# Memory softmax: the rows' sums taken by ScalarE with the exponentials instead of by VectorE

## What was changed

Each exponential also accumulates its row's sum, and writes it into the column of `den` that VectorE's sum wrote before. VectorE's sum over `px` is left out; the reciprocal and the product stay.

```diff
                     for t in range(NT):
-                        last = nc.scalar.activation(px[:, 2 * h + t], PS[:, 4 + h, t * S:(t + 1) * S], ACT.Exp, scale=1.0 / 16, bias=low[:, 2 * h + t:2 * h + t + 1])
+                        last = nc.scalar.activation(px[:, 2 * h + t], PS[:, 4 + h, t * S:(t + 1) * S], ACT.Exp, scale=1.0 / 16, bias=low[:, 2 * h + t:2 * h + t + 1],
+                                                    accum_out=den[:, 2 * h + t:2 * h + t + 1])
                     last.then_inc(xe_ready, 1)
...
                     dve.wait_ge(xe_ready, XH * l + h + 1)
-                    own(nc.vector.tensor_reduce(den[:, hs], px[:, hs], AX.X, ALU.add))
                     own(nc.vector.reciprocal(den[:, hs], den[:, hs]))
                     TTop(px[:, hs], px[:, hs], bc(den[:, hs], 256), ALU.mult).then_inc(xp_ready, 1)
```

## What the kernel has to compute

```python
def memory_cross_attention(x, mem, wq, wkv, wo):
    bsz, s_len, _ = x.shape                       # 256 rows, D_MODEL = 1024
    q = (x @ wq).reshape(bsz, s_len, X_HEADS, X_HEAD_DIM)       # 4 heads of 256
    kv = (mem @ wkv).reshape(bsz, mem.shape[1], 2, X_HEADS, X_HEAD_DIM)
    k, v = kv[:, :, 0], kv[:, :, 1]
    s = jnp.einsum('bshd,bmhd->bhsm', q, k).astype(jnp.float32) * (X_HEAD_DIM ** -0.5)
    p = jax.nn.softmax(s, axis=-1).astype(v.dtype)
    o = jnp.einsum('bhsm,bmhd->bshd', p, v).reshape(bsz, s_len, D_MODEL)
    return o @ wo
```

## Baseline

| | |
|---|---|
| time, median of 3 runs | 2526.55 us (2523.8 to 2529.41) |
| profiled execution, its own time | 2524.61 us |
| its span | 2522.8 us |
| PE busy | 2392.3 us (95%) |
| DVE busy | 1666.9 us (66%) |
| ACT busy | 1175.7 us (47%) |
| mean granted TensorE clock | 0.983 |

### Profiler output for the unedited kernel

One profiled execution on the slowest core, in us unless ns is written; L12 is line 12 of the kernel. 1 busy time (PEld: TensorE's weight loads), 2 busy tenths in 40 slices (PEclk: granted clock), 3 DMA queues, 4 the chain that ended last, 5 costly groups with the idle time before them and its releaser, 6 DMA issues.

```text
span 2522.8 us, 38725 instructions
## 1 busy us (share of the span) xinstructions
PE 2392.3 (95%) x14259; PEld 1991.8 (79%) x14306; DVE 1666.9 (66%) x2105; ACT 1175.7 (47%) x1433; POOL 101.6 (4%) x82
## 2 busy tenths in 40 slices
PE   9999999999999999999998989999999989999997
PEld 8998887998899888799886768986555776976554
DVE  5666766666666676666643566668888457568887
ACT  5554423443654542344432334447675333447674
POOL 0000041000000013000000000000000000000000
PEclk9999999999999999999999999999999999999998
DMA  6667403566566730366562424568996532569995
GB/s 199 185 182 234 126 1 98 162 189 185 157 185 203 221 92 1 101 184 190 177 193 92 151 92 142 167 215 311 327 338 230 181 109 76 169 216 316 324 340 204
DMA packets 386970, 458.11 MB, mean 182 GB/s; under 512 B 18542, under 2 KB 273170, under 8 KB 386706
## 3 DMA queue, kind: packets, MB, share of 16 engines
q1 hardware_dynamic: 381824, 446.35, 55.5%
q10 hardware_dynamic: 5010, 9.98, 1.2%
HBM read 451.56 MB, written 1.05 MB: 179 GB/s over the span
## 4 chain that ended last, share of the span: by engine, by line
PE 51%; issue 36%; DVE 8%; ACT 2%; POOL 2%; DMA 1%; SPq 0%; DVEq 0%; ACTq 0%; POOLq 0%; PEldq 0%
PE PS L2121 4%; PE PS L2123 4%; PE PS L2122 4%; PE PS L2010 3%; PE PS L2012 3%; PE PS L2011 3%; PE PS L2222 2%; PE PS L2027 2%; PE PS L2224 2%; PE PS L2028 2%; PE PS L2223 2%; PE PS L2029 2%; PE PS L2141 1%; PE PS L2516 1%; DVE wlo L1846 1%
## 5 line engine op out<-in xcount | busy, mean ns | idle before, releaser
L1210 DVE TENSOR_TENSOR wlo<-raw,whi 128x1024 fp32r<-128x1024 f32 x336 | 409.8, 1223 | 294.6 <-ACT whi L754 291.7
L754 ACT ACTIVATE whi<-raw 128x1024 fp32r<-128x1024 f32 x336 | 353.6, 1055 | 355.7 <-PE PS L2012 288.0
L2010 PE MATMUL PS<-xTh,whi 128*128 128x256 f32 x1792 | 508.3, 284 | 6.1 <-DVE xTl L1177 4.1
L2011 PE MATMUL PS<-xTl,whi 128*128 128x256 f32 x1792 | 507.0, 283 | 0.0
L2012 PE MATMUL PS<-xTh,wlo 128*128 128x256 f32 x1792 | 507.0, 283 | 0.0
L2010 PEld LDWEIGHTS PS<-xTh,whi 128*128 128x128 f32 x1792 | 343.5, 192 | 12.5 <-DVE xTl L1177 5.1
L2011 PEld LDWEIGHTS PS<-xTl,whi 128*128 128x128 f32 x1792 | 343.5, 192 | 4.0
L2012 PEld LDWEIGHTS PS<-xTh,wlo 128*128 128x128 f32 x1792 | 343.5, 192 | 0.0
L1846 DVE TENSOR_TENSOR wlo<-raw,whi 128x1024 fp32r<-128x1024 f32 x188 | 221.9, 1220 | 26.9 <-ACT whi L801 26.5
L801 ACT ACTIVATE whi<-raw 128x1024 fp32r<-128x1024 f32 x188 | 190.4, 1052 | 34.6 <-DMA raw<-in_l_e_down_dram 12.1
L2222 PE MATMUL PS<-whi,xTh 128*128 128x416 f32 (+2 forms) x480 | 180.7, 376 | 16.0 <-DVE xTl L1177 5.6
(11 more groups left out here) (492 smaller groups left out, 4508.1 us busy)
## 6 DMA issues: line engine op xcount, KB each, us to landing
raw<-in_l_e_gate_dram SPq DMA_DIRECT2D x128, 512.0 KB, 5.1
raw<-in_l_e_up_dram SPq DMA_DIRECT2D x128, 512.0 KB, 6.0
raw<-in_l_e_down_dram SPq DMA_DIRECT2D x128, 512.0 KB, 4.7
raw<-in_ffn_w_gate_dram SPq DMA_DIRECT2D x88, 512.0 KB, 5.4
raw<-in_ffn_w_up_dram SPq DMA_DIRECT2D x88, 512.0 KB, 6.3
raw<-in_ffn_w_down_dram SPq DMA_DIRECT2D x88, 512.0 KB, 3.4
raw<-in_w_in_dram SPq DMA_DIRECT2D x64, 416.0 KB, 4.0
raw<-in_l_xkv_dram SPq DMA_DIRECT2D x32, 512.0 KB, 3.8
```

The lines of the kernel that those rows point to most:

```text
L754: nc.scalar.activation(whi[:, m if slot is None else slot], raw[:, m, j], ACT.Copy).then_inc(hi_done[m], 1)
L1210: nc.vector.tensor_tensor(wlo[:, w], raw[:, m, j], whi[:, w].bitcast(F32), ALU.subtract).then_inc(lo_done[m], 1)
L2010: mm(out_, whi[:, m, ks], xTh[:, k, :], start=(k == 0), stop=False)
L2011: mm(out_, whi[:, m, ks], xTl[:, k, :], start=False, stop=False)
```

## Forecast, written ahead of the run

VectorE's chain was taken to bound each layer's memory attention. The chain's 4.3 us alone gave 2522.3 us, with the clock 2519.5 to 2520.3; the forecast was 2521 us, between 2518 and 2525 8 times in 10.

## Measured

The kernel needs nearly the same time, 0.39% less.

The changed kernel takes 2514.25 us (median of 19 runs, 2510.61 to 2523.48), and the kernel before 2523.83 us beside it (19 runs). The ratio is 0.9961, with an interval from 0.9952 to 0.9970: 9.8 us faster, between 7.6 and 12.1.

What follows compares the result with a forecast made beforehand.

Steps and rivals of the forecast that it cites:

- The chain: Memory attention of each layer: without VectorE's sums its last product ends earlier, 2.15 us a layer, 4.3 us in all.
- ScalarE's cost: Accumulator read of 0.25 us behind each exponential, mostly overlapped; a head's pair goes from 0.84 to about 1.1 us.
- The clock: TensorE's value products may keep full clock with less idle: 1 us or more a layer, even chance, about 1.3 us expected.
- What went on behind: After the attention: work starts when TensorE is done, its weights already there, so the gain should last to the end.

## Review

### Why the prediction was wrong

The forecast was 2521 us, 5.5 us below 2526.55, with 2518 to 2525 as the range. The gain was 9.8 us (ratio 0.9961), which from the same starting time would be 2516.7 us; its interval, 7.6 to 12.1 us, reaches from 2514.4 to 2519.0.

**The main cause.** VectorE's four sums a layer stood on the path to TensorE's value products. Without them the last transposes start 10.11 us after the first score product, where it was 12.35 (2.24 us a layer), and TensorE, waiting 1.44 us between the heads' transposes instead of 3.45, no longer falls to half clock, which gives back 1.5 to 1.7 us more. From the first score product to the projection it is 17.33 us in both layers, where it was 21.02 and 21.24: 7.6 us of the 9.8 seen in place.

**The chain: right.** The forecast laid the instructions out anew, and of the four sums' 2.72 us let only 2.15 us a layer be had, since VectorE falls back on TensorE's pace. It was 2.24 us, and VectorE's round for a head went from 2.32 to 1.73 us, the pace at which TensorE delivers scores.

**ScalarE's cost: right, and smaller than laid out.** With the reads of the accumulator a head's pair of exponentials was put at 1.1 us, and it takes 1.03. With the sums taken by ScalarE as well as by VectorE the kernel's time is that of before (ratio 0.9999, 0.9987 to 1.0011), and with no sum on either (the softmax divided by a constant) the attention is only 0.19 us shorter than with the accumulation. The Trainium skill, "ScalarE: Activation LUTs", section "What it computes", says that an activation can give an accumulator output beside its result; here the trace shows it, as a second instruction of 0.19 to 0.20 us.

**The clock: this step failed.** The forecast said that TensorE, with less idle time left, might keep its full clock through the value products. That mechanism is right, but the term was too small: an even chance, and 1 us "or somewhat more" a layer, came to 1.3 us in all, where it measured 3.15 us. The clock held in both layers, and in all eight attentions, in five traces, in which the sums were off VectorE. The size came from the first layer's value products alone (8.12 us, where score products of the same shape took 7.15). It left out the last transposes, which ran at half clock too (1.11 us against 0.66), and the second layer, whose value products took 8.33 us. The trace of before had all of this. That this part is the clock, and not the shorter chain, was shown without the change: with the sums left on VectorE and TensorE kept busy with products of zeros in its waits, the chain was as long as before (12.34 us), the granted clock stayed at 1.00 where it had been 0.50, and the attention fell to 19.55 us, the kernel to a ratio of 0.9979 (0.9964 to 0.9993). The Trainium skill, "TensorE: Matmul & The Clock Gate", section "What's actually happening", has the same two levels, half and full, set by how busy the engine has been; the traces agree, with 0.50 and 1.00 (1.2 and 2.4 GHz). So the clock's term is 21.02 - 19.55 = 1.47 us in the first layer and 21.24 - 19.56 = 1.68 in the second. With it in the sum the forecast would have been 4.3 (twice 2.15) + 3.15 = 7.45 us of gain, or 2519.1 us. That is inside the range of 2518 to 2525 us, but still over the measured 2516.7: the rest, some 2 us, the forecast put at nothing, and where it comes from is open (below).

**What went on behind: kept.** The forecast let the gain last to the end, and it wasn't lost later: the kernel's 9.8 us are no less than the attentions' 7.6. With the second layer alone changed the ratio was 0.9979 (0.9965 to 0.9994), with the first alone 0.9983 (0.9969 to 0.9998), together 0.38%.

**What stays open.** The comparisons of the whole change gave 9.8 us (7.6 to 12.1) and, once more, a ratio of 0.9957 (0.9942 to 0.9972); the two attentions hold 7.6 us, the very end of the first interval. So 2 us or more beside them are likely, but not certain. In the second comparison the mean granted clock rose from 0.9832 to 0.9858. The attentions' two half-clock stretches, 3.4 us each, are worth 0.0013 of that; the other 0.0013 is twice its standard error. At equal clock the changed kernel was ahead by 5.3 us (standard error 0.7), which fits the chain's 4.5 and something more as well. So most of the excess seems to go with the clock elsewhere, but this was not shown. Outside the attentions I added up 80.5 us at half clock in the trace of before, 78.7 and 74.2 in two traces of the changed kernel; but the experiments' traces lie between 72.6 (the sums on both engines) and 95.6 us (the zero products in the waits), so one trace each can't tell an effect of the change from the scatter. And the kernel with no sum at all, whose attentions are shorter still, had a mean clock of 0.9847 in 9 runs against 0.9833 beside it, no more than its two attentions account for, which speaks against an effect of the shorter chain elsewhere. It was not settled.

### What to carry to other kernels

When a sum over a row stands between two other instructions in a chain, let the engine that makes the row accumulate it; lay the chain out again to see whose pace takes over, since here 2.24 of 2.72 us came off. If TensorE waits in that chain and works at half clock behind it, count everything that runs in the half-clock stretch as part of the gain, transposes too. Where such a wait can't be shortened, filling it with idle products may already give back the clock's part; here it gave back all of it, 1.47 and 1.68 us.

### What was not expected of the hardware

The run-to-run scatter of this kernel goes with the granted clock. Of 23 runs of before the fastest took 2520.07 us, at a mean clock of 0.987, and the slowest 2536.42 us, at 0.978, and a straight line through the 23 has 2.0 us for each 0.001 of clock. In a span of 2523 us, 0.001 is 5 us at half clock, so by this estimate 2.5 us is the most that it can cost. The same idle pattern doesn't cost the same each time: in the run with the sums on both engines the attention took 21.24 us in the first layer and 20.52 in the second, at equal starts of the last transposes (12.34 us), because in the second the clock fell about 1.5 us earlier against the scores (10.9 against 12.5 us after the first), partly in a wait, where it costs nothing. And the accumulator read hides well: after 0.47 us of exponential the next one starts only 0.09 us behind the read's start.
